# The last gate-half transfers move from GpSimd's queue to ScalarE's

### Which function is being tuned?

```python
def _peer(h, wq, keys1, keys2, u, v):
    ...
    def blk(args):
        xt, et, gt = args
        us = jnp.take(u, et, axis=0)
        a = jax.nn.gelu(jnp.einsum('td,tkd->tk', xt, us), approximate=False) * gt
        vs = jnp.take(v, et, axis=0)
        return jnp.einsum('tk,tkd->td', a, vs)
    ...
    ada = jax.nn.silu(c) @ w_ada[l] + b_ada[l]
    shift1, scale1, gate1, shift2, scale2, gate2 = jnp.split(ada, 6, axis=-1)
    ...
    x = x + gate2[:, None, :] * _peer(h2, ...)
return _rmsnorm(x, final_norm_g)
```

### What does the change do?

The six requests leave GpSimd's program. ScalarE makes them on its own hardware queue, in its loop over groups of two pairs. After gelu of group 13 (pairs 26 and 27) it waits for `v_used` to reach 27 and 28 and asks for blocks 1 and 2. After gelu of group 14 it waits for 29 and asks for block 3. The number of bytes, the buffers and the semaphores are the same.

```diff
@@ gpsimd
                     .then_inc(S(f"rows_in{pair % N_SLOTS}"), 16)
-            for b in range(EARLY, BLOCKS - FIRST):
-                n = PAIRS + b - EARLY
-                buffer_free(n)
-                for m in range(HALVES):
-                    pool.dma_start(rows_of(n, m), a["w_gate"][b, :, m, :, :].rearrange("p a n -> p (a n)")).then_inc(S(f"gate_in{b}{m}"), 16)
@@ scalar
+            def load_gate(b):
+
+                n = PAIRS + b - EARLY
+                act.wait_ge(S("v_used"), n - N_SLOTS + 1)
+                for m in range(HALVES):
+                    act.dma_start(rows_of(n, m), a["w_gate"][b, :, m, :, :].rearrange("p a n -> p (a n)")).then_inc(S(f"gate_in{b}{m}"), 16)
+
             for g in range(groups):
...
                 act.activation(gel[:, GROUP * g:GROUP * g + GROUP], dots[:, GROUP * g:GROUP * g + GROUP], ACT.Gelu)\
                    .then_inc(S("gelu_done"), 1)
+                for b in range(EARLY, BLOCKS - FIRST):
+                    if g == (PAIRS + b - EARLY - N_SLOTS) // GROUP:
+                        load_gate(b)
```

### Where does the old version spend its time?

The page is one execution under the profiler, slowest core; times in us unless marked ns, Lnnn a source line. Parts: engine busy times, 40 slices in busy tenths (PEclk is TensorE's granted clock), DMA queues, the critical chain, the costliest instruction groups (busy, mean ns, idle before and its releaser), DMA issues.

```text
span 955.7 us, 7600 instructions; the slowest of 8 cores (951.1 to 955.7 us)
## 1 busy us (share of the span) xinstructions
PE 631.1 (66%) x3220; PEld 252.5 (26%) x3220; DVE 284.2 (30%) x391; ACT 108.1 (11%) x194; POOL 59.1 (6%) x63
## 2 busy tenths in 40 slices
PE   3475579778887888789789898675585323223326
PEld 0031123224332333233333264231242100000004
DVE  1002031354344316442441111000221564444432
ACT  0110110001110001001022232000122000000001
POOL 2000000000000000000000000000002122222210
PEclk9677589999999999999999879766677565555558
DMA  9999999999999999999999999999999999999995
GB/s 278 346 336 337 345 340 346 345 344 343 334 342 342 343 346 342 344 345 341 342 348 346 346 342 348 342 345 345 342 340 344 344 346 343 342 346 345 346 343 191
DMA packets 22940, 322.78 MB, mean 338 GB/s; under 512 B 2549, under 2 KB 2678, under 8 KB 2810
## 3 DMA queue, kind: packets, MB, share of 16 engines
q1 hardware_dynamic: 17002, 242.61, 73.8%
q0 software_dynamic: 5904, 79.69, 24.1%
HBM read 322.03 MB, written 0.26 MB: 337 GB/s over the span
## 4 chain that ended last, share of the span: by engine, by line
DMA 71%; PE 22%; DVE 4%; issue 2%; ACT 0%; SPq 0%; DVEq 0%
DMA ring<-stream_dram 55%; DMA ring<-uv_dram,eidx 15%; PE ps L728 8%; PE ps L742 4%; PE ps L1093 2%; PE ps L790 1%; DVE acc L1142 1%; DVE ring L1467 1%; DMA facts<-facts_dram 1%; PE ps L758 1%; PE ps L1035 1%; PE ps L880 1%; PE ps L892 0%; PE ps L933 0%; PE ps L1108 0%
## 5 line engine op out<-in xcount | busy, mean ns | idle before, releaser
L728 PE MATMUL ps<-ring,hT 128*128 128x512 f32 x576 | 282.2, 646 | 71.7 <-DMA ring<-stream_dram 69.3
L728 PEld LDWEIGHTS ps<-ring,hT 128*128 128x128 f32 x576 | 115.2, 206 | 240.7 <-issue 143.5
L1142 DVE SCALAR_TENSOR_TENSOR acc<-ring,cs,acc 128x2048 f32<-128x2048 f32 x45 | 105.8, 2351 | 131.3 <-DMA ring<-stream_dram 128.3
L1093 PE MATMUL ps<-ring,fa 128*32 128x512 f32 x208 | 47.4, 1049 | 83.5 <-DVE fa L1458 83.5
L1467 DVE CUSTOM_DVE_ANT_0 ring<-ring,h2rep 128x2048 f32<-128x2048 f32 x26 | 59.5, 2292 | 85.1 <-DMA ring<-uv_dram,eidx 85.1
L790 PE MATMUL ps<-ring,csb 128*32 128x512 f32 x256 | 50.6, 932 | 44.8 <-DMA ring<-stream_dram 43.2
L742 PE MATMUL ps<-ring,hT 128*32 128x512 f32 x448 | 63.2, 656 | 7.0 <-DMA ring<-stream_dram 7.0
L470 POOL DMA_INDIRECT ring<-uv_dram,eidx x26 | 40.3, 1551 | 98.2 <-PE ps L1093 76.7
L1093 PE MATMUL ps<-rows,fa 128*32 128x512 f32 x48 | 11.6, 1060 | 47.9 <-DVE fa L1458 43.1
L758 PEld LDWEIGHTS ps<-consts,ps_sb 128*128 128x128 f32 x224 | 34.7, 234 | 26.1 <-issue 26.0
L1093 PEld LDWEIGHTS ps<-ring,fa 128*32 128x32 f32 x208 | 8.4, 163 | 120.4 <-DVE fa L1458 99.4
(11 more groups left out here) (274 smaller groups left out, 390.1 us busy)
## 6 DMA issues: line engine op xcount, KB each, us to landing
ring<-stream_dram SPq DMA_DIRECT2D x114, 2048.0 KB, 25.2
ring<-stream_dram POOLq DMA_DIRECT2D x3, 2048.0 KB, 26.2
ring<-w_gate_dram POOLq DMA_DIRECT2D x6, 1024.0 KB, 24.3
hT<-xT_dram SPq DMA_DIRECT2D x1, 2048.0 KB, 33.0
keys<-keys_dram SPq DMA_DIRECT2D x1, 1024.0 KB
ring<-uv_dram,eidx POOLq DMA_INDIRECT x26, 27.8
out_dram<-sqf SPq DMA_DIRECT2D x1, 256.0 KB, 2.1
facts<-facts_dram SPq DMA_DIRECT2D x1, 96.0 KB, 10.3
```

Source lines behind the costliest of these rows:

```text
L728: mm = pe.matmul(ps[t][:, :], hT[:, 4 * j + k, P * t:P * t + P], ring[:, c % RING, k, :], start=(j == 0 and k == 0), stop=(j == 3 and k == 3))
L1093: mm = pe.matmul(ps[2][OWN * g:OWN * g + OWN, :], fa[:, (pair // GROUP) % 2, pair % GROUP, :], rows_of(pair, 1)[:, W * g:W * g + W], start ...
L1142: ins = dve.scalar_tensor_tensor(d, w, cs[:, k:k + 1], d, ALU.mult, ALU.add)
```

### How fast was the old version?

| what | value |
| --- | --- |
| measured time, median of 3 | 957.94 us (957.88 to 961.32) |
| span of the profiled execution | 955.7 us, slowest of 8 cores (951.1 to 955.7) |
| memory read over the span | 322.03 MB, 337 GB/s |
| TensorE busy | 66% of the span |
| DMA share of the chain that ended last | 71%, of it the gathers 15% |
| gate halves, GpSimd's queue | 6 of 1024 KB, median 24.3 us from issue to landing |
| gathers into the ring's buffers, GpSimd's queue | 26, median 27.8 us to landing |
| DMA engines between 911 and 923 us | 99% busy, 339 GB/s |

### What did the forecast say?

The prediction took the 16 DMA engines, 99% busy, to set the pace at the end, with waits running through the last gather: 957.9 + 9.5 (later landing) - 2.1 (gap given back) = 965.3 us, range 960 to 971 us.

### Faster or slower?

Change in run time: +0.37%.

The kernel after takes 961.61 us (median of 6 runs, 960.46 to 964.97), beside 957.92 us for the kernel before in 6 runs on the same chip. The ratio is 1.0037, 95% interval 1.0022 to 1.0052: slower by 3.7 us, 2.1 to 5.0 us by the interval.

The account below looks back on a forecast made before the run.

Parts of the forecast that it names:

- The gate halves are not late, so nothing is to be won: End of kernel: TensorE has no wait on a landing among its gate halves, so asking for them sooner has nothing to win.
- The queues share the engines: On ScalarE's queue nothing puts the halves behind; they share the DMA engines with gathers that the chain is waiting for.
- Two thirds for the gathers: From 910.9 us, the gathers' estimated share of the DMA engines beside the halves; an equal split would add up to 15 us.
- the two reasons given for two thirds: GpSimd's queue had 63% of busy time beside a hardware queue; a gathered row is 16 KB, a gate row 8 KB.
- the delay of the last gather: Sharing the engines makes 19 us of service 28.5 us, so the last gather lands near 939.4 us, 9.5 us later.
- 19 us of remaining service: Exclusive DMA service the gathers had left at 910.9 us, until the last one landed at 929.85 us: about 19 us.
- The gap given back: TensorE's 2.1 us "issue" gap among the gate halves goes, as transfers are nearly done when the last gather lands.
- The likeliest class: Whole kernel slower by over 0.5%, given 76%; within 0.5% had 21%, faster by over 0.5% had 3%.

### Why the prediction had the cause right and the size too large

**The main cause.** The change makes the kernel 3.7 us slower (ratio 1.0037, 1.0022 to 1.0052) because the gate halves, in a queue of their own, run beside the last three gathers in place of behind them. The DMA engines were 99% busy there. In the same 12 us and at the same 339 GB/s the gathers move 2.85 MB in place of 4.07 MB, and the last one, with which the end of the kernel waits, takes 37.35 us in place of 29.75 us. With the same requests held until the gathers had landed it took 29.5 us. Made by SyncE in place of ScalarE they cost the same (37.95 us, ratio 1.0054 beside 1.0046 for ScalarE), so it is not ScalarE's time.

**"The gate halves are not late, so nothing is to be won": right.** TensorE had no wait on them before, and their landing after 22.3 us in place of 24.3 us shortened nothing.

**"The queues share the engines": right, and so was the share.** Two thirds for the gathers was an estimate. The runs show turns line for line, whatever the length of a line. In the 11 us from the first packet of the halves, on the slowest core, dividing the bytes by the length of a line:

| line of the halves | gathers' packets of 16 KB | halves' packets | halves' part of the bytes | last gather |
| --- | --- | --- | --- | --- |
| 4 KB | 180 | 193 | 21% | 35.1 us |
| 8 KB | 155 | 153 | 33% | 37.35 us |
| 16 KB | 107 | 120 | 53% | 45.7 us |

That is 0.9 to 1.0 gather packets for one of the halves at each length, and the longer the lines, the later the last gather. With lines of 8 KB the gathers got 68.9% of the engines' time (66.2 and 67.5% in two other runs). The Trainium skill's page "DMA: Bandwidth & Descriptors", section "Queues, rings and completion order", says that each engine goes round its queues a packet at a time, where a packet may hold several descriptors. The counts agree with that rule as against turns by bytes.

Of the two reasons given for two thirds, only the lengths of the lines hold. The other was a stretch of the kernel before, from 708 to 726 us, in which GpSimd's queue had 63% beside a hardware queue. There the lines of both queues were 16 KB, and the hardware queue ran dry within the stretch. While both were full the two were nearly even, and at the end they were not. From 708 to 712 us and from 723 to 726 us:

```profile
q0 software_dynamic: 47, 0.77, 53.4%
q1 hardware_dynamic: 48, 0.67, 46.4%
...
q0 software_dynamic: 68, 0.95, 88.8%
q1 hardware_dynamic: 9, 0.10, 9.6%
```

That its 63% lay so near to two thirds was luck.

**The step that failed: the delay of the last gather, put at 9.5 us, measured 7.6 us.** The prediction divided 19 us of remaining service by two thirds, counted from the moment of the request, as if the halves took their turns at once. They did not. ScalarE asked at 908.44 us, and until 912.2 us the gathers still had the engines to themselves (queues from 908.4 to 912.2 us, with no line for q10):

```profile
DMA packets 93, 1.31 MB, mean 345 GB/s; under 512 B 13, under 2 KB 13, under 8 KB 13
...
q0 software_dynamic: 93, 1.31, 98.7%
```

The first packet of the halves moved at 912.3 us, 3.9 us after the request (3.5 to 4.3 us over the eight cores). That is 14.1 us after the request of the last gather (median over the cores), which before took 29.75 us, so 15.7 us were left and not 19. With two thirds for the gathers 15.7 us become 23.5 us, a delay of 7.8 us, beside the 7.6 us measured. The same working, with four fifths for the gathers beside lines of 4 KB and one half beside lines of 16 KB, gives 33.6 us for the last gather (measured 35.1) and 44.7 us (measured 45.7), so it is good to 1.5 us.

It cannot be exact, as the service left was not exclusive for all 16 engines. Before, some of them had gone on to the halves while others still worked on the last gather: from 923 to 930 us the queue moved 263 packets with 2.40 MB, where a window with gathers alone had 281 packets with 4.07 MB. The last gather lands with its last packets, and the share is a mean over all engines.

**The gap given back, put at 2.1 us, measured 2.6 us for the whole end.** Its size was nearly right. The reason given was that the transfers would be nearly done; 1.6 MB of the 6.3 MB still moved after 936 us, when the last gather had landed, but they were over before TensorE came to the place of the gap. The gap, TensorE's stop of 1.4 to 3.2 us at the same matmul on all eight cores, comes from the gate data in the DMA engines. With the six transfers left out of the kernel before, the stop is gone on every core and the end takes 20.75 us in place of 23.0 us. With lines of 4 KB, which keep the engines busy longer, it is back on every core (3.3 us on the slowest).

What arrives late is most likely a block of instructions. Counted from TensorE's first gate half, a 16 KB packet on the instruction queue starts 4.7 to 5.5 us in on the eight cores before, and 4.0 to 7.0 us in with lines of 4 KB; all sixteen stop. It starts 1.6 to 2.3 us in after the change and 1.6 to 2.6 us in without the transfers; none of those sixteen stops. That the packet is TensorE's is not shown, as the profile names no engine for it. The Trainium skill's page "Runtime: NRT & Kernel Launch", section "Instruction fetch mechanics", has instructions arrive in blocks of 16 KiB and the cost of a crossing mostly hidden. The 16 KB packets agree; if the stop is such a crossing, it was not hidden here, with 1.4 to 3.2 us.

**The sum.** 9.5 - 2.1 = 7.4 us was forecast, 965.3 us; 7.6 - 2.6 = 5.0 us stands in the traces, and 3.7 us (2.1 to 5.0) in the times, half of the forecast. Of the 1.3 us between the two, 1.0 us is that the last gather was asked for sooner in the traced execution of the kernel after (896.7 against 897.8 us, medians over the cores). Whether the change has a part in that is not shown. Four kernels with the same work up to there, on one other chip, asked between 917.9 and 920.3 us, so 1 us is within the scatter of single executions. The likeliest class, slower by over 0.5%, was wrong: 0.4% lies within. On another chip the ratio was 1.0046.

### What carries over to other kernels?

When the DMA engines are full, another queue adds no bandwidth: it only takes away the order. Here the transfers that are needed last did best in the same queue behind those needed first. Holding their requests until the last gather had landed freed the gathers (29.5 us) but left 30.4 us behind them, and was no quicker than the requests made early (ratio 1.0067, beside 1.0054 on the same chip and 1.0037 on the first). Where two queues must compete, the one with longer lines gets more bytes. A transfer on another queue begins to take its turns only some 4 us after the request when the engines are full, so count the shared stretch from its first packet. And a share read from an older stretch is good only if both queues were full all through it. When work on TensorE has an "issue" gap at the same instruction on every core, look for an instruction packet among the DMA queues there before blaming the program.

### What did the runs show of the hardware?

- Two queues with work on the same engines took turns nearly packet for packet, so lines of 4, 8 and 16 KB got 21, 33 and 53% of the bytes against lines of 16 KB.
- The first packet of a half moved 3.5 to 4.3 us after the request, on all eight cores, while the engines worked on the other queue (98.7% busy on the slowest core). Held until the engines were empty, it moved 1.0 to 2.5 us after.
- It made little difference whether the second queue was ScalarE's or SyncE's (30.7 and 33.0% of the busy time in two runs, and 32.0%).
- TensorE stopped for 1.4 to 3.2 us on all eight cores where a 16 KB instruction packet came late beside gate data, 3.3 us on the slowest core with 4 KB lines still under way, and not at all without that data.
